# Moving convolution passes, weight loads and depthwise taps within fixed instruction queues

## The chip, the cores and the metric

The kernel runs on all 8 cores of one Trainium2 chip, each with its own tokens and the same weights, and no core talks to another. The time is the device time of the slowest core, in microseconds (us). Five engines of a core appear here, each with an instruction queue that it works off in order: TensorE (PE, with its weight loads as PEld), VectorE (DVE), ScalarE (ACT), GpSimd (POOL) and SyncE (SP). POOL and SP also issue DMA transfers.

## The reference, cut to what matters

Two layers over 8 prompts of 2048 positions and 128 samples of 4 new positions, model width 1024, both groups 1024 channels wide, in 8 heads of 128 channels:

```python
h = rmsnorm(x, norm_g)
a_val, a_gate, z_a, gb, gc, hb, z_b = jnp.split(h @ w_in, splits, axis=-1)
u = a_val * jax.nn.sigmoid(a_gate)                    # group A
ca, new_a = causal_dwconv(u, buf_a, conv_a_w)         # width 31
ca = head_layernorm(ca + conv_a_b, ln_a_g, ln_a_b)    # over the 128 channels of a head
y_a = jax.nn.silu(ca) * jax.nn.silu(z_a)
v = gc * hb                                           # group B
cb, new_b = causal_dwconv(v, buf_b, conv_b_w)         # width 3
y_b = gb * cb * jax.nn.silu(z_b)
x = x + jnp.concatenate([y_a, y_b], axis=-1) @ w_out
```

After the second layer a last RMSNorm follows. The last 30 rows of `u` and the last 2 of `v` are outputs too.

## The kernel before, in words

A core holds one prompt and 16 samples, 2112 tokens in five blocks: four of 424 and a last one (block 4) of 416, of which 64 are the samples'. Everything lies transposed, channels on the partitions. `x_sb` and the normalized `h_sb` stay on the chip. A layer is group A, head after head, and then group B, head after head; a head is five steps, one per block. Each output projection takes four heads: group A's first four in heads 4 and 5 of A, its last four in head 0 of B, B's in heads 3 and 7. `out_block` computes 8 row blocks of 4 matmuls, and DVE adds each to `x_sb` (L398).

There is no scheduler: the order in which the program calls `P.op` is each engine's order, and semaphores carry the dependences between engines. What is written earlier on an engine's queue runs earlier, and a waiting instruction holds all behind it.

**Group A.** A step projects gate, value and z (three groups of 8 matmuls, L332). ACT takes the tanh of the gate (L595), DVE makes `u` from it and the value (L609), ACT takes the SiLU of z (L623). The wide convolution then needs `u` shifted and spread over partitions: SP copies it with 4 DMAs a block (8 for block 4) into `rep` (L583, "the copies"). Three convolution passes serve a head, 32 small matmuls each (L447): one for blocks 0 and 1, one for blocks 2 and 3, one for block 4. `pipe(at, b)` is called at four points of step b (0: before the gate projection, 1: behind it, 2: behind the value projection, 3: behind the z projection) and puts the later stages in: the pass with DVE's two copies of its result (`cb`, L452), the mean-removing matmuls (L466, `st_mean`) with ACT's square, the variance matmul, `st_rstd` on ACT (Ln L494 and Exp L496, with an activation table loaded before and after), `st_tt` (DVE, L502), `st_silu` (ACT, L509) and `st_y` (DVE, L516). The pass for blocks 0 and 1 stands at step 3 of the head, that for blocks 2 and 3 at step 0 of the next head, that for block 4 at step 2 of the next head. The passes use PSUM banks 4 and 5 or 6 and 7; bank 4 and 5 are read last by `st_tt` of the pair before. Head 0 of B runs the last stages of A's head 7 in the same way. The samples' convolution runs on POOL after step 4 (`a_samp`, L425 to L434).

**Weights.** `wsl` has 10 slots of 128x1024. `w_load` issues the next loads on POOL's queue, as far as slots are free; `gate` makes a load wait for a writer of the named tile as well. `w_get` issues at once whatever of its slots has not been issued. `w_free` releases slots.

**Group B.** A step projects z, Bg, C and hb. ACT takes SiLU(z) (L714), DVE multiplies Bg in (L719), ACT copies C (L729), DVE multiplies C and hb into `v`, kept in `ubuf` (L740). The taps of a block need `v` of its neighbour, so `b_taps` of block b (L691, two or more L694, and the product into `y_sb`, L697) stands on DVE behind the product L740 of block b+1. The output projection of head 0 uses four PSUM banks in turn; all others use the eight.

## Time and profile before

| | |
|---|---|
| median of 3 runs | 1388.2 us (1383.68 to 1398.49) |
| the profiled execution, its own time | 1385.28 us |
| its span on the slowest core (core 2) | 1383.7 us |
| spans of the eight cores | 1363.4 to 1383.7 us |
| TensorE busy | 1216.2 us (88% of the span) |
| VectorE, ScalarE, GpSimd busy | 772.0, 500.5, 241.8 us |
| mean granted TensorE clock, core 2 | 0.963 |

A busy share is read against the span. TensorE's idle time stands in many short waits; a row of the view of waits names who ended them. The granted clock has two levels, 1.2 and 2.4 GHz, and stands as 0.50 and 1.00; a stretch at 0.50 costs up to half its length. Rows of the timeline give start, duration, engine, line, operation, tiles, and in brackets the idle time before and what ended it; equal instructions that follow each other are one row with their count.

### The profile page before, as it was taken

The page shows a single profiled execution, that of the slowest core. Times are in us where ns is not written, and L with a number is a line of the kernel's source. Part 1 is how long each engine was busy: PE and PEld are TensorE (multiplying, and loading weights), DVE is VectorE, ACT ScalarE, POOL GpSimd, SP SyncE. Part 2 cuts the span into 40 slices and gives each one's busy share as a digit, 9 for nine tenths or more (in the row PEclk, how much of TensorE's full clock was granted, in tenths as well). Part 3 has the DMA queues.
Part 4 walks back from the last instruction along what each step waited for, and adds up shares of the span by engine and source line. Part 5 has one row for each costly group of instructions (what it writes and reads, how often), then busy time and mean ns, then how long its engine had stood idle before and what let it go on. Part 6 is the DMA issues. An engine that isn't in the chain of part 4 may idle for free.

```text
span 1383.7 us, 22884 instructions; the slowest of 8 cores (1363.4 to 1383.7 us)
## 1 busy us (share of the span) xinstructions
PE 1216.2 (88%) x7706; PEld 638.7 (46%) x7706; DVE 772.0 (56%) x1470; ACT 500.5 (36%) x748; POOL 241.8 (17%) x341
## 2 busy tenths in 40 slices
PE   4788899989889989998878889989797999899983
PEld 1344455445445545554434445544453554455431
DVE  2643456435656675666833335644366566566676
ACT  4665634664211101113344555356531110011242
POOL 0233313333010000000003333323210100000000
PEclk9999999999999999999989999999999999999997
DMA  9855543775061132311254554266532320222127
GB/s 242 177 94 94 94 75 60 114 117 81 1 119 31 32 80 39 54 32 16 24 92 84 94 91 87 53 97 110 93 28 31 55 38 16 47 31 31 17 101 158
DMA packets 98753, 101.24 MB, mean 73 GB/s; under 512 B 34448, under 2 KB 79760, under 8 KB 98576
## 3 DMA queue, kind: packets, MB, share of 16 engines
q1 hardware_dynamic: 76800, 57.56, 21.2%
q0 software_dynamic: 20880, 37.89, 18.4%
q10 hardware_dynamic: 960, 4.34, 1.0%
q8 instruction: 64, 1.05, 0.4%
q14 instruction: 49, 0.40, 0.1%
HBM read 92.93 MB, written 13.37 MB: 77 GB/s over the span
## 4 chain that ended last, share of the span: by engine, by line
PE 65%; DVE 10%; DMA 8%; ACT 8%; issue 5%; SPq 2%; DVEq 0%; ACTq 0%
PE ps L332 58%; DMA rep<-ubuf 7%; PE ps L447 4%; DVE acc L694 2%; SPq L583 2%; ACT sq L351 2%; ACT L494 2%; PE ps L466 2%; DVE x_sb L398 1%; ACT rstd_t L494 1%; PE ps L340 1%; ACT rstd_t L496 1%; DMA x_sb<-xT 1%; DVE h_sb L376 1%; DVE x_sb L384 1%
## 5 line engine op out<-in xcount | busy, mean ns | idle before, releaser
L332 PE MATMUL ps<-h_sb,wsl 128*128 128x424 bf16 (+1 forms) x4400 | 824.9, 344 | 4.5 <-ACT sz_t L714 3.3
L332 PEld LDWEIGHTS ps<-h_sb,wsl 128*128 128x128 bf16 x4400 | 427.5, 98 | 371.3 <-issue 28.4
L332 PE MATMUL ps<-y_sb,wsl 128*128 128x424 bf16 (+1 forms) x1280 | 252.1, 357 | 41.8 <-DVE x_sb L398 18.2
L398 DVE TENSOR_TENSOR x_sb<-x_sb,ps 128x424 f32<-128x424 f32 (+1 forms) x320 | 183.8, 591 | 58.4 <-PE ps L332 38.0
L332 PEld LDWEIGHTS ps<-y_sb,wsl 128*128 128x128 bf16 x1280 | 128.1, 101 | 162.1 <-issue 70.3
L314 POOL DMA_DIRECT2D wsl<-w_in_r x112 | 60.1, 540 | 785.3 <-PE ps L332 611.9
L609 DVE SCALAR_TENSOR_TENSOR ubuf<-th_t,ps 128x424 bf16<-128x424 f32 (+1 forms) x80 | 46.4, 581 | 166.3 <-PE ps L332 136.4
L714 ACT ACTIVATE sz_t<-ps 128x424 f32<-128x424 f32 (+1 forms) x80 | 41.8, 522 | 266.0 <-PE ps L332 266.0
L729 ACT ACTIVATE th_t<-ps 128x424 f32<-128x424 f32 (+1 forms) x80 | 41.7, 522 | 248.7 <-PE ps L332 243.6
L447 PE MATMUL ps<-rep,wc 128*32 128x424 bf16 (+1 forms) x1536 | 75.2, 343 | 60.3 <-DMA rep<-ubuf 36.8
L740 DVE TENSOR_TENSOR ubuf<-ps,th_t 128x424 bf16<-128x424 f32 (+1 forms) x80 | 46.6, 582 | 127.6 <-PE ps L332 127.6
L694 DVE SCALAR_TENSOR_TENSOR acc<-ubuf,cw_b_sb,acc 128x424 f32<-128x424 bf16 (+2 forms) x176 | 106.6, 606 | 19.1 <-DVE acc L694 0.9
L595 ACT ACTIVATE th_t<-ps 128x424 f32<-128x424 f32 (+1 forms) x80 | 41.6, 520 | 186.5 <-PE ps L332 167.3
L431 POOL TENSOR_TENSOR sq<-sq 128x480 f32<-128x480 f32 (+3 forms) x128 | 94.6, 739 | 18.7 <-POOL sq L431 0.4
L452 DVE CAST cb<-ps 128x424 bf16<-128x424 f32 (+1 forms) x96 | 47.1, 508 | 76.3 <-PE ps L447 74.5
L447 PEld LDWEIGHTS ps<-rep,wc 128*32 128x32 bf16 x1536 | 39.3, 102 | 94.2 <-issue 84.7
L502 DVE SCALAR_TENSOR_TENSOR tt_t<-ps,cbias,rstd_t 128x424 f32<-128x424 f32 (+1 forms) x80 | 49.4, 651 | 41.2 <-ACT rstd_t L496 41.2
L719 DVE TENSOR_TENSOR sz_t<-ps,sz_t 128x424 f32<-128x424 f32 (+1 forms) x80 | 47.3, 592 | 38.8 <-PE ps L332 30.5
L376 DVE SCALAR_TENSOR_TENSOR h_sb<-x_sb,vecs_sb,rstd_t 128x424 bf16<-128x424 f32 (+1 forms) x80 | 47.4, 651 | 33.9 <-ACT rstd_t L369 33.9
L425 POOL TENSOR_TENSOR sq<-usam,hista 128x992 f32<-128x992 bf16 x32 | 59.3, 1854 | 37.0 <-DVE oa_t L609 34.7
L358 PE MATMUL ps<-sq,ones_s 128*128 128x424 bf16 (+1 forms) x120 | 33.1, 376 | 35.8 <-ACT sq L351 33.7
L351 ACT ACTIVATE sq<-x_sb 128x848 bf16<-128x848 f32 (+1 forms) x60 | 50.8, 899 | 32.1 <-DVE x_sb L398 22.6
(51 smaller groups left out, 725.8 us busy)
## 6 DMA issues: line engine op xcount, KB each, us to landing
wsl<-w_in_r POOLq DMA_DIRECT2D x112, 256.0 KB, 5.0
rep<-ubuf SPq DMA_DIRECT2D x256, 109.0 KB, 3.9
wsl<-w_out_r POOLq DMA_DIRECT2D x32, 256.0 KB, 4.9
x_sb<-xT SPq DMA_DIRECT2D x16, 424.0 KB, 14.8
y_fm<-x_sb SPq DMA_DIRECT2D x16, 424.0 KB, 2.7
rep<-ubuf SPq DMA_DIRECT2D x128, 47.0 KB, 2.2
hista<-hist_a SPq DMA_DIRECT2D x16, 255.5 KB, 4.4
oa_copy<-sa_orig ACTq DMA_DIRECT2D x2, 1664.0 KB, 9.8
```

The lines of the kernel that those rows point to most:

```text
L314: P.op("pool", (lambda e, i=i, s=s: e.dma_start(out=wsl[:, s, :], in_=wseq[i])), reads=list(gate), writes=[w_r[s]], chan=ch_w[s], name=f"w ...
L332: ins = e.matmul(bank(bk, n), lhsT=l_, rhs=r_, start=(i == 0), stop=(i == len(pairs) - 1))
L351: P.op("act", (lambda e, s=s, kp=kp: e.activation(out=sq[:, s, :, 0:n], in_=x_sb[:, 2 * kp:2 * kp + 2, c0:c0 + n], func=AF.Square)), reads ...
L376: P.op("dve", (lambda e, k=k: e.scalar_tensor_tensor(out=h_sb[:, k, c0:c0 + n], in0=x_sb[:, k, c0:c0 + n], scalar=vecs[:, gcol0 + k:gcol0 ...
L398: P.op("dve", (lambda e, bk=bk, m=m: e.tensor_tensor(out=x_sb[:, m, c0:c0 + n], in0=x_sb[:, m, c0:c0 + n], in1=bank(bk, n), op=ALU.add)), ...
L425: P.op("pool", (lambda e: e.tensor_tensor(out=prod[:, :, :], in0=win(e), in1=hista[:, UHN:UHN + WA].unsqueeze(2).broadcast_to([128, WA, 32 ...
L431: P.op("pool", (lambda e, n=n, h=h: e.tensor_tensor(out=prod[:, 0:n - h, :], in0=prod[:, 0:n - h, :], in1=prod[:, h:n, :], op=ALU.add)), r ...
L447: ins = e.matmul(psum[32 * q:32 * q + 32, banks[h], 0:n], lhsT=wc[:, ms, NM * t + m, :], rhs=rep[:, rp, t, off:off + n], start=(m == 0), s ...
L452: P.op("dve", (lambda e, h=h: e.tensor_copy(cb[:, h, 0:n], bank(banks[h], n))), reads=[bank_r[banks[h]]], writes=[cb_r[h]])
L502: P.op("dve", (lambda e: e.scalar_tensor_tensor(out=tt_t[:, it, 0:n], in0=bank(bd, n), scalar=cbc, in1=s["rstd"], op0=ALU.add, op1=ALU.mult)),
L694: P.op("dve", (lambda e, o=o, v=v, wcol=wcol: e.scalar_tensor_tensor(out=o, in0=v, scalar=wcol, in1=o, op0=ALU.mult, op1=ALU.add)), reads= ...
L719: P.op("dve", (lambda e: e.tensor_tensor(out=sz_t[:, isz, 0:n], in0=bank(bgb, n), in1=sz_t[:, isz, 0:n], op=ALU.mult)), reads=[bank_r[bgb] ...
```

## The change

- **Passes.** In `pipe`, each convolution pass and DVE's copies of its result move from point 0 to point 1 of the same step, behind the gate projection. `st_mean` moves from points 1 and 2 to points 2 and 3. `st_y` and the single block's `st_tt` stay at point 0.
- **Ln and Exp.** At step 4 ACT does the pair's Ln and Exp, and then the single block's Ln and Exp; before, both Ln came first.
- **Weight loads in group A.** Instead of one load in each step, there are two in step 2 (behind `u` of block 2), one in step 3 where a slot is free, and one in step 4 (behind the tanh). At the start fewer loads are issued at once.
- **Group B.** The taps of blocks 1 and 3 move forward in the next step, between the products L719 and L740. In head 0 the taps of blocks 0, 2 and 4 move behind the adds of the output projection, and its rotation has six or eight banks.

```diff
@@ -520,50 +520,53 @@
     cur = {}
 
     def pipe(at, b):
+        single = [cur["s"]] if "s" in cur else []
+        tail = b == 3 and single and not q_conv and "g" not in cur
         if at == 0:
-            gp = None
-            if q_conv and q_conv[0]["at"] == b:
-                gp = cur["g"] = q_conv.pop(0)
-                st_conv(gp, (6, 7) if b == 2 else (4, 5))
             if b % 2 == 0:
                 while q_y:
                     st_y(q_y.pop(0))
-            if b == 0 and "s" in cur:
-                st_tt(cur["s"])
-            if b == 3 and "s" in cur and gp is None:
-                st_var_mm(cur["s"], 7)
-                st_rstd([], [cur["s"]])
-        gp = cur.get("g")
-        if at == 1:
-            if b == 3 and "s" in cur and gp is not None:
-                st_var_mm(cur["s"], 7)
-            if b in (0, 2, 3) and gp is not None:
-                st_mean(gp, 0)
-            if b == 2 and gp is not None:
-                cur["s"] = cur.pop("g")["sts"][0]
-            if b == 0 and "s" in cur:
-                st_silu(cur["s"])
-            if b in (1, 4) and gp is not None:
-                for i, s in enumerate(gp["sts"]):
+            if b == 0 and single:
+                st_tt(single[0])
+            if tail:
+                st_var_mm(single[0], 7)
+                st_rstd([], single)
+        elif at == 1:
+            if b == 3 and single and not tail:
+                st_var_mm(single[0], 7)
+            if b in (1, 4) and "g" in cur:
+                pair = cur["g"]["sts"]
+                for i, s in enumerate(pair):
                     st_var_mm(s, (6 if b == 1 else 2) + i)
-                st_rstd(gp["sts"], [cur["s"]] if b == 4 and "s" in cur else [])
-        if at == 2:
-            if b in (0, 3) and gp is not None:
-                st_mean(gp, 1)
-            if b == 0 and "s" in cur:
+                st_rstd(pair, [])
+                if b == 4 and single:
+                    st_rstd([], single)
+            if q_conv and q_conv[0]["at"] == b:
+                cur["g"] = q_conv.pop(0)
+                st_conv(cur["g"], (6, 7) if b == 2 else (4, 5))
+            if b == 0 and single:
+                st_silu(single[0])
+        elif at == 2:
+            if b in (0, 2, 3) and "g" in cur:
+                st_mean(cur["g"], 0)
+                if b == 2:
+                    cur["s"] = cur.pop("g")["sts"][0]
+            if b == 0 and single:
                 st_y(cur.pop("s"))
-            if b in (1, 4) and gp is not None:
-                for s in gp["sts"]:
+            if b in (1, 4) and "g" in cur:
+                for s in cur["g"]["sts"]:
                     st_tt(s)
-            if b == 3 and gp is None and "s" in cur:
-                st_tt(cur["s"])
-        if at == 3:
-            if b in (1, 4) and gp is not None:
+            if tail:
+                st_tt(single[0])
+        else:
+            if b in (0, 3) and "g" in cur:
+                st_mean(cur["g"], 1)
+            if b in (1, 4) and "g" in cur:
                 for s in cur.pop("g")["sts"]:
                     st_silu(s)
                     q_y.append(s)
-            if b == 3 and gp is None and "s" in cur:
-                st_silu(cur["s"])
+            if tail:
+                st_silu(single[0])
                 q_y.append(cur.pop("s"))
 
     def a_copy(st):
@@ -646,12 +649,15 @@
         pipe(3, b)
         if b == NB - 1:
             w_free(2)
-            w_load(1)
+            w_load(1, gate=[th_r[st["th"]]])
             a_samp(0)
             a_samp(1)
             w_free(1)
         else:
-            w_load(1, gate=[th_r[st["th"]]])
+            if b == 2:
+                w_load(2, gate=[u_r[2]])
+            elif b == 3:
+                w_load(1, gate=[th_r[st["th"]]])
 
     def a_finish(l):
         P.op("dve", (lambda e: e.tensor_scalar_mul(out=oa_t[:], in0=oa_t[:], scalar1=0.5)), reads=oa_r, writes=oa_r)
@@ -663,6 +669,10 @@
              reads=[histb_r], writes=[vh_r])
 
     b_pend = []
+
+    def b_flush():
+        while b_pend:
+            b_taps(b_pend.pop(0))()
 
     def b_taps(st):
         l, j, b, isz = st
@@ -720,6 +730,8 @@
              reads=[bank_r[bgb], sz_r[isz]], writes=[sz_r[isz]])
         if g is not None:
             pipe(2, b)
+        if b_pend and b_pend[0][2] % 2:
+            b_flush()
         if mid is not None:
             mid()
         if g is None:
@@ -744,14 +756,11 @@
             gate(vsam[:, VHN:], npr, n, [vs_r])
             gate(ob_t[:, j, 0:1], HQ - 1, HQ, [ob_r[j]])
             gate(ob_t[:, j, 1:], npr - 1, n, [ob_r[j]])
-        for st in b_pend:
-            b_taps(st)()
-        b_pend.clear()
-        st = (l, j, b, isz)
-        if not last:
-            b_pend.append(st)
-            return None
-        return b_taps(st)
+        if g is None:
+            b_flush()
+        b_pend.append((l, j, b, isz))
+        if last and g is None:
+            b_flush()
 
     def b_finish(l):
         P.op("sp", (lambda e: e.dma_start(out=ob_p[:, l], in_=ob_t[:, :, 0:WB - 1])), reads=ob_r, chan=ch_ob)
@@ -761,7 +770,7 @@
     w_load(1)
     w_load(2, gate=[x_r[1][0]])
     P.op("pool", (lambda e: e.dma_start(out=um[:], in_=um_d)), writes=[um_r], chan=ch_c[5])
-    w_load(NW - 3, gate=[x_r[7][NB - 1]])
+    w_load(2, gate=[x_r[7][NB - 1]])
 
     def first_head():
         slots = w_get(3)
@@ -816,6 +825,7 @@
              reads=[bank_r[7]], writes=[cbias_r])
         evac(2)
         evac(3)
+        w_load(2, gate=[u_r[3]])
         a_hist(0, 0)
 
         def pipe4(at, b):
@@ -844,6 +854,7 @@
             elif at == 2:
                 st_y(s)
 
+    b0_rot = ((2, 3, 6, 7, 0, 1), (0, 1, 4, 5, 6, 7, 2, 3), (2, 3, 4, 5, 0, 1), (0, 1, 4, 5, 2, 3), (2, 3, 4, 5, 6, 7, 0, 1))
     out_rot = ((0, 2, 3, 1), (1, 0, 2, 3), (3, 1, 0, 2), (0, 3, 2, 1), (2, 3, 1, 0))
     for l in range(DEPTH):
         for j in range(8):
@@ -908,19 +919,20 @@
             for b in range(NB):
                 if j == 0:
                     g = 8 * NB + b
-                    write_y = b_step(l, j, b, slots[0:4], g)
+                    b_step(l, j, b, slots[0:4], g)
                     if b == NB - 1:
                         w_free(4)
                     w_load(4)
-                    ob = Rot([2, 3, 0, 1] if g % 2 == 0 else [0, 1, 2, 3])
-                    out_block(b, slots[4:8], ob.next)
+                    out_block(b, slots[4:8], Rot(b0_rot[b]).next)
+                    if b % 2:
+                        b_taps(b_pend.pop(0))()
+                    elif b == NB - 1:
+                        b_flush()
                 else:
-                    write_y = b_step(l, j, b, slots[0:4], mid=(lambda: out_norm(b - 2)) if outs and b >= 2 else None)
+                    b_step(l, j, b, slots[0:4], mid=(lambda: out_norm(b - 2)) if outs and b >= 2 else None)
                     if b == NB - 1:
                         w_free(4)
                     w_load(4)
-                if write_y is not None:
-                    write_y()
             if outs and j:
                 out_norm(NB - 2)
                 out_norm(NB - 1)
```

On DVE, in group A from step 4 of a head (its two `st_tt`) to step 2 of the next, the rows before (`cb` are the copies of a pass, `y_sb` the finished products):

```order
L502 SCALAR_TENSOR_TENSOR tt_t<-ps,cbias,rstd_t 128x424 x2
L452 CAST cb<-ps 128x424 x2
L516 TENSOR_TENSOR y_sb<-tt_t,sz_t 128x424 x2
L502 SCALAR_TENSOR_TENSOR tt_t<-ps,cbias,rstd_t 128x416
L609 SCALAR_TENSOR_TENSOR ubuf<-th_t,ps 128x424
L516 TENSOR_TENSOR y_sb<-tt_t,sz_t 128x416
L609 SCALAR_TENSOR_TENSOR ubuf<-th_t,ps 128x424
L502 SCALAR_TENSOR_TENSOR tt_t<-ps,cbias,rstd_t 128x424 x2
L452 CAST cb<-ps 128x176 x2
L516 TENSOR_TENSOR y_sb<-tt_t,sz_t 128x424 x2
```

and now:

```order
L502 SCALAR_TENSOR_TENSOR tt_t<-ps,cbias,rstd_t 128x424 x2
L516 TENSOR_TENSOR y_sb<-tt_t,sz_t 128x424 x2
L502 SCALAR_TENSOR_TENSOR tt_t<-ps,cbias,rstd_t 128x416
L452 CAST cb<-ps 128x424 x2
L612 SCALAR_TENSOR_TENSOR ubuf<-th_t,ps 128x424
L516 TENSOR_TENSOR y_sb<-tt_t,sz_t 128x416
L612 SCALAR_TENSOR_TENSOR ubuf<-th_t,ps 128x424
L502 SCALAR_TENSOR_TENSOR tt_t<-ps,cbias,rstd_t 128x424 x2
L516 TENSOR_TENSOR y_sb<-tt_t,sz_t 128x424 x2
L452 CAST cb<-ps 128x176 x2
```

The copies of both passes now stand behind the two products of the pair, and in step 0 behind the single block's `st_tt` as well; before they stood ahead of them.

On POOL, from the second half of the samples' convolution of the last head of group A in layer 0 into group B, before:

```order
L425 TENSOR_TENSOR sq<-usam,hista 128x992
L431 TENSOR_TENSOR sq<-sq 128x480
L431 TENSOR_TENSOR sq<-sq 128x256
L431 TENSOR_TENSOR sq<-sq 128x128
L431 TENSOR_TENSOR sq<-sq 128x64
L434 TENSOR_TENSOR cbs<-sq 128x32
L314 DMA wsl<-w_in_r 128x1024 x12
L314 DMA wsl<-w_out_r 128x1024 x4
```

and now:

```order
L425 TENSOR_TENSOR sq<-usam,hista 128x992
L431 TENSOR_TENSOR sq<-sq 128x480
L431 TENSOR_TENSOR sq<-sq 128x256
L431 TENSOR_TENSOR sq<-sq 128x128
L431 TENSOR_TENSOR sq<-sq 128x64
L434 TENSOR_TENSOR cbs<-sq 128x32
L314 DMA wsl<-w_out_r 128x1024
L314 DMA wsl<-w_in_r 128x1024 x12
```

One load of `w_out_r`, the fourth of the four that the first output projection of group B waits for, now stands behind the samples' convolution; before, all four were ahead of it.

On DVE, in step 4 of group B's head 3 (`acc` holds the taps' sums, `x_sb` the adds of the output projection of block 2), before:

```order
L719 TENSOR_TENSOR sz_t<-ps,sz_t 128x416
L398 TENSOR_TENSOR x_sb<-x_sb,ps 128x424 x8
L740 TENSOR_TENSOR ubuf<-ps,th_t 128x2x176
L740 TENSOR_TENSOR vsam<-ps,th_t 128x64
L740 TENSOR_TENSOR ob_t<-ps,th_t 128x1
L740 TENSOR_TENSOR ob_t<-ps,th_t 128x65
L691 TENSOR_SCALAR acc<-ubuf,cw_b_sb 128x424
L694 SCALAR_TENSOR_TENSOR acc<-ubuf,cw_b_sb,acc 128x424 x2
L697 TENSOR_TENSOR y_sb<-acc,sz_t 128x424
```

and now:

```order
L729 TENSOR_TENSOR sz_t<-ps,sz_t 128x416
L701 TENSOR_SCALAR acc<-ubuf,cw_b_sb 128x424
L704 SCALAR_TENSOR_TENSOR acc<-ubuf,cw_b_sb,acc 128x424 x2
L707 TENSOR_TENSOR y_sb<-acc,sz_t 128x424
L398 TENSOR_TENSOR x_sb<-x_sb,ps 128x424 x8
L752 TENSOR_TENSOR ubuf<-ps,th_t 128x2x176
L752 TENSOR_TENSOR vsam<-ps,th_t 128x64
L752 TENSOR_TENSOR ob_t<-ps,th_t 128x1
L752 TENSOR_TENSOR ob_t<-ps,th_t 128x65
```

The taps of block 3 moved ahead of the adds and of the products of block 4.

## Rows read from the trace of the kernel before

**Rows 1.** Who waited for whom, TensorE: total us, times, longest us.
```profile
PE ps L447 <- DMA rep<-ubuf: 36.8, 13, 5.1
...
PE ps L447 <- DVE tt_t L502: 20.1, 11, 1.9
PE ps L332 <- DVE x_sb L398: 18.2, 8, 4.7
...
PE ps L332 <- DVE y_sb L697: 16.6, 9, 3.9
...
PE ps L466 <- DVE cb L452: 6.2, 12, 0.8
```

**Rows 2.** Stretches at half clock after waits, group A: us, busy, PEclk; sum of nine.
```profile
121.20:124.60 3.40, 3.33 (x34) 1.43 (x35) 0.80 (x2) 0.00 (x0) 0.00 (x0) 0.50 0.96 133
...
sum 36.70, PE 36.63 PEld 15.14 DVE 11.53 ACT 0.00 POOL 2.93; mean PE 4.07 PEld 1.68 DVE 1.28 ACT 0.00 POOL 0.33
```

**Rows 3.** The same of group B, four stretches.
```profile
sum 19.21, PE 19.21 PEld 8.17 DVE 13.63 ACT 0.00 POOL 0.00; mean PE 4.80 PEld 2.04 DVE 3.41 ACT 0.00 POOL 0.00
```

**Rows 4.** TensorE's timeline, 131 to 140 us: start, us, work, [idle before].
```profile
131.00 0.52 PE L332 MATMUL ps<-d,ones_v 128*128 128x424 bf16 x2
131.36 2.98 PE L332 MATMUL ps<-h_sb,wsl 128*128 128x416 bf16 x16
136.09 1.62 PE L447 MATMUL ps<-rep,wc 128*32 128x424 bf16 x32 [1.75 <-DVE tt_t L502]
137.64 1.61 PE L332 MATMUL ps<-h_sb,wsl 128*128 128x424 bf16 x8
```

**Rows 5.** ScalarE's timeline, same stretch.
```profile
131.80 1.28 ACT L494 ACT_TABLE_LOAD   x1
133.09 1.28 ACT L494 ACTIVATE rstd_t<-ps 128x848 f32<-128x848 f32 x2
134.26 1.35 ACT L496 ACTIVATE rstd_t<-rstd_t 128x848 f32<-128x848 f32 x2
135.63 1.28 ACT L623 ACT_TABLE_LOAD   x1
...
137.34 1.36 ACT L509 ACTIVATE tt_t<-tt_t,vecs_sb 128x424 f32<-128x424 f32 x2
```

**Rows 6.** VectorE's timeline, same stretch.
```profile
137.11 1.32 DVE L452 CAST cb<-ps 128x424 bf16<-128x424 f32 x2 [0.60 <-PE ps L447]
138.34 1.27 DVE L516 TENSOR_TENSOR y_sb<-tt_t,sz_t 128x424 bf16<-128x424 f32 x2
139.53 0.64 DVE L502 SCALAR_TENSOR_TENSOR tt_t<-ps,cbias,rstd_t 128x416 f32<-128x416 f32 x1
```

**Rows 7.** DMA issues, 141.9 to 144.2 us: count, KB, median us to landing.
```profile
rep<-ubuf SPq DMA_DIRECT2D x4, 109.0 KB, 3.6
```

**Rows 8.** DMA issues, 146.8 to 149.2 us.
```profile
rep<-ubuf SPq DMA_DIRECT2D x4, 109.0 KB, 6.0
```

**Rows 9.** TensorE's timeline, end of group A, layer 0.
```profile
321.23 0.52 PE L332 MATMUL ps<-d,ones_v 128*128 128x424 bf16 x2
...
334.43 5.90 PE L332 MATMUL ps<-y_sb,wsl 128*128 128x424 bf16 x32
```

**Rows 10.** GpSimd's timeline, same stretch.
```profile
335.92 0.25 POOL L434 TENSOR_TENSOR cbs<-sq 128x32 bf16<-128x32 f32 x1
336.48 1.12 POOL L314 DMA_DIRECT2D wsl<-w_in_r  x2 [0.31 <-issue]
```

**Rows 11.** DMA issues, 336 to 338 us.
```profile
wsl<-w_in_r POOLq DMA_DIRECT2D x2, 256.0 KB, 6.5
```

**Rows 12.** TensorE's timeline, group B head 3, layer 0.
```profile
474.14 5.89 PE L332 MATMUL ps<-y_sb,wsl 128*128 128x424 bf16 x32 [1.08 <-DVE y_sb L697]
...
511.32 1.93 PE L332 MATMUL ps<-y_sb,wsl 128*128 128x424 bf16 x5 [3.88 <-DVE y_sb L697]
```

**Rows 13.** VectorE's timeline, group B head 7, block 4.
```profile
659.28 0.59 DVE L398 TENSOR_TENSOR x_sb<-x_sb,ps 128x424 f32<-128x424 f32 x1 [3.39 <-PE ps L332]
```

## The prediction

> **What bounds the kernel now.** TensorE is busy 88% of the span on the page, so time can come only from its idle stretches and from those at the lower clock. I read the view of waits first, for TensorE [rows 1]. Three of its rows belong to group A: the convolution pass waits for its copies (36.8 us in 13 waits) or for the tt product that still reads its banks (20.1 us in 11), and the mean matmul waits for the copies of the pass's result (6.2 us in 12), together 63.1 us. Two belong to output projections of group B: 18.2 us for the adds to x, 16.6 us for products that are not written yet. Then I asked for the granted clock behind these waits. In group A nine stretches of 36.70 us in all run at 0.50, that is 1.2 GHz [rows 2]; each begins at or in one of the 13 copy waits, and none follows a tt wait of 1.9 us or less. At half clock they cost up to 18.4 us. Group B has four such stretches behind its longest waits, 19.21 us in all [rows 3], so up to 9.6 us.
>
> **Group A: passes behind the gate projection.** Zero of all times is the end of the gate projection of block 4, at 131.00 us [rows 4]. From there TensorE has the variance matmuls (0.36 us to the next row) and two projections (2.98 us for 16 matmuls, so 1.45 each with the overlap), then waits 1.75 us and runs the pass, 1.55 us from its start to that of the next projection. ScalarE meanwhile loads a table, does two Ln and two Exp, loads a table back, and ends the pair's SiLU at 137.34 + 1.36 = 138.70, so at +7.7 [rows 5]. VectorE's two products follow from 138.34, and the single block's tt runs 139.53 to 140.17, so it ends at +9.2 [rows 6]. All of ScalarE's chain is work without gaps; the new order cannot shorten it.
>
> In the changed order of step 0 TensorE comes to the pass at 0.36 + 2.9 + 1.45 = +4.7; the banks are read out by about +5.3, and the second half of the pass needs the second bank only 0.8 us in. So the wait for tt is gone. The pass and the value projection take it to +7.7, where the mean matmul now stands. It needs the two copies of the pass's result, and these now stand behind both products and the single tt on VectorE. Those end at +9.2, and 0.4 us later still: with the pair's Ln and Exp first, the pair's Exp waits for its Ln instead of running behind the other Ln (133.09 to 134.26 is 1.17 us for two Ln; I estimate 0.4 us more for the whole chain). Two copies of 0.6 us follow (1.32 us with TensorE's pace in [rows 6]), so the mean starts at about +10.9. The new wait is 3.2 us, in the 13 places where a pass of step 0 follows without an output projection in between. Both ends: 1.75 us as now if the products were early, 4 us if the copies come at the slower pace.
>
> Step 2 in the same way: the chain has no single block's Ln and Exp there (0.65 us less), so the products end at +7.9 behind the end of block 1's gate projection; two short copies (176 of 424 columns) give +8.5. TensorE comes there at 0.36 + 2.9 + 1.45 + 0.7 + 1.45 = +6.9. That is 1.6 us, in 12 heads, where 0.5 us is waited now.
>
> The copies: those issued with nothing beside them land after 3.6 us [rows 7], those behind two weight loads after 6.0 us [rows 8]. With no load between a head's end and its step 2, and the pass 1.45 us later, I take the wait at step 3 as gone, but for about 2.5 us in head 0 of layer 1, where the steps are short. The two loads now delay the copies of block 2, which have three steps left.
>
> So group A waits 13 x 3.2 + 12 x 1.6 + 2.5 = 63.3 us where it waits 63.1 now: **zero**. The lower clock followed nine of 13 copy waits, and I count the same for the 13 new waits of 3.2 us: zero again.
>
> The Trainium skill, "DMA: Bandwidth & Descriptors", section "Queues, rings and completion order", says that each DMA engine takes turns between the queues, packet by packet; by that, a load moved to step 2 slows other copies as much as it slowed these. The difference between rows 7 and 8 agrees; what it would make of the time is a rival below.
>
> The Trainium skill, "ScalarE: Activation LUTs", section "What ACT_TABLE_LOAD costs", puts about 1.38 us of drain behind each 1.28 us table load; by it both new waits would be 2.8 us longer, an estimate of 70 us more over 25 places. The trace has 1.28 us for the load and the first Ln 1.29 us behind its start [rows 5], so the sum goes by the rows.
>
> **Group A: the load that comes too late.** With fewer loads per head, the last of the four output weights is not issued before group B asks for it, and it then stands on GpSimd's queue behind the samples' convolution. The last gate projection ends at 321.23 and the first output projection starts at 334.43 without a wait, at +13.2 [rows 9]. GpSimd is done with the samples at 335.92 + 0.25, and issues its next load at 336.48, at +15.3 [rows 10]; two loads there take 6.5 us to land [rows 11]. A load with none ahead of it should land sooner, and not before the smaller copies with nothing beside them (3.6 us); I take 5.5: the projection starts at +20.8, 7.5 us later than now, of which 1.4 us is the step-0 wait counted above. With a stretch at half clock behind it (mean 4.07 us in [rows 2], so 2.0 us) this costs 8.1 us, in two layers **+16**. Ends: +9 (3.6 us to land, no lower clock) and +19 (6.5 us).
>
> **Group B.** In head 0 the adds stand ahead of the taps and have six or eight banks, so the 18.2 us go. In its step 2 the copies of the last pass come behind one block's taps and two products: a new mean wait of about 1.5 us in each layer, +3. At heads 3 and 7 the taps of blocks 1 and 3 are done a projection earlier; this takes away the waits in front of the projections of blocks 1 and 3, such as the 3.88 us, but not those of blocks 0 and 2, at most 1.08 us each in three places [rows 12]. So at least 13.4 of the 16.6 us go. What covers the moved taps: at head 7, VectorE, busy without a break behind block 4, sits idle 3.39 us ahead of the adds where the taps now stand [rows 13]; elsewhere the gap between the two products. Without that cover they would hold the product of block 4, and the adds. With the waits, the stretches at half clock go, 9.6 us at most. Sum: -18.2 + 3 - 13.4 - 9.6 = **-38**. Ends: -25 (no clock regained, 1.5 us left in each place of head 0) and -42.
>
> At the very start fewer loads stand beside the first copies, and the two loads behind block 3 stand beside the next; I take zero, between -3 and +3.
>
> **Sum.** 0 - 38 + 16 = -22 us on an execution of 1385.3 us gives 1363; the median lies 2.9 us above it, so 1366.
>
> **Rivals.**
> 1. *VectorE's order costs nothing.* The products are ready earlier than I work out, and all 63.1 us and the 18.4 us of clock go. The late load then stalls longer by 3.2 us a layer. -81.5 - 38 + 22 = -97, so 1291; with half of it, 1330. For it: step 0 has three points until the mean. Against: ScalarE's chain has no gap in it. 0.16.
> 2. *The late load is hidden*, because the step-0 wait and the copies push the projection back as far: 1350. Against: 7.5 us is twice the wait. 0.10.
> 3. *The loads slow the copies of blocks 2 and 3 instead*, and the pass of step 0 waits for them. Two loads beside copies cost 2.4 us; beyond the 3.2 us that the products make it wait anyway about 1.4 us is left at 13 places, +18: 1384. This is what the page's rule would do. For: the loads now stand right beside the copies of block 2. Against: the copies of block 3 come a step later. 0.10.
> 4. *Slower: the waits of step 0 and 2 pull the clock down each time.* 25 waits, each with 2.0 us lost, are 51 us for 18.4 now, +33: with the rest 1399. It decides if a wait of 1.6 us is enough to lower the clock. Against: the tt waits are as long, and nothing followed them. With the step-0 wait at 4 us as well, 1409. 0.10.
>
> My forecast has 0.54, with a range of its own from 1350 to 1384.
>
> **Numbers.** A measurement of this kernel can tell about 1% from no change: 1374 and 1402. Faster: 0.54 x 0.7 + 0.16 + 0.10 = 0.64, and I take 0.60, since the sum rests on two terms of opposite sign. Slower: 0.10. Same: 0.30. The range goes from 1325, where half of rival 1 is left out, to 1398, which leaves out rival 4.
>
> **What would show it.** The pass's rows "<-DMA rep" and "<-DVE tt_t" shrink to a few us; the mean matmul's row "<-DVE cb" grows from 6.2 to about 60 us, with single waits near 3.2 and 1.6. The first output projection of group B waits 5 to 7 us for a weight load, twice. The rows of adds and products fall below 4 us. If the mean's row stays below 20 us, the forecast is wrong to the slow side; if the copies' row stays above 20, or the clock falls behind waits below 2 us, to the fast side.

## The result, and the profile after

The changed kernel takes 1362.11 us (median; 1360.83 to 1365.98), the kernel before 1386.63 us beside it: ratio 0.9835, 95% interval 0.9803 to 0.9867, so 22.9 us less (18 to 27). The prediction was 1366 us, a sum of -22 us. The spans of the eight cores are 1351.9 to 1359.8 us, and the mean granted clock of the slowest core rose from 0.963 to 0.973. Ratios and their intervals leave disturbed executions out; some medians below include them, so a ratio decides where the two differ.

First the view of waits of the changed kernel, TensorE on the slowest core (total us, times, longest us), which answers to [rows 1]:

```profile
PE ps L466 <- DVE cb L452: 45.8, 25, 2.9
...
PE ps L447 <- DMA rep<-ubuf: 13.5, 4, 7.0
PE ps L332 <- ACT sz_t L626: 11.8, 6, 3.8
PE ps L332 <- DMA wsl<-w_out_r: 5.6, 2, 3.2
PE ps L447 <- DVE tt_t L502: 4.8, 5, 2.5
...
PE ps L332 <- DVE y_sb L707: 2.7, 3, 1.0
...
PE ps L332 <- DVE x_sb L398: 0.2, 1, 0.2
```

The three rows of group A sum to 64.1 us (45.8 + 13.5 + 4.8), where they were 63.1; in the mean of the eight cores they are 58.8 us and were 65.7. Most of the wait has only changed its name. The two rows of group B fell from 34.8 to 2.9 us. Two things are new: the wait for the load of the output weights, which was foreseen, and waits of up to 3.8 us for a SiLU, which were not.

How the exchange looks at one step 0, which answers to [rows 4, 6]: TensorE's timeline of the changed kernel (start, us, work, idle before), and below it VectorE's.

```profile
133.82 0.52 PE L332 MATMUL ps<-d,ones_v 128*128 128x424 bf16 x2
134.18 4.46 PE L332 MATMUL ps<-h_sb,wsl 128*128 128x416 bf16 x24
140.08 1.62 PE L447 MATMUL ps<-rep,wc 128*32 128x424 bf16 x32 [1.45 <-DVE tt_t L502]
141.63 1.61 PE L332 MATMUL ps<-h_sb,wsl 128*128 128x424 bf16 x8
145.63 0.86 PE L466 MATMUL ps<-cb,um_sb 128*128 128x424 bf16 x2 [2.39 <-DVE cb L452]
```

```profile
136.84 0.41 DVE L416 TENSOR_SCALAR usam<-hista 128x480 bf16<-128x480 f32 x1 [5.56 <-DMA hista<-hist_a]
...
139.28 1.22 DVE L502 SCALAR_TENSOR_TENSOR tt_t<-ps,cbias,rstd_t 128x424 f32<-128x424 f32 x2
141.39 2.52 DVE L516 TENSOR_TENSOR y_sb<-tt_t,sz_t 128x424 bf16<-128x424 f32 x2 [0.89 <-ACT tt_t L509]
143.83 0.64 DVE L502 SCALAR_TENSOR_TENSOR tt_t<-ps,cbias,rstd_t 128x416 f32<-128x416 f32 x1
144.39 1.09 DVE L452 CAST cb<-ps 128x424 bf16<-128x424 f32 x2
```

The pass ends at 141.70, and its result could be copied then; VectorE first does two products and a tt, and the copies end at 145.48. TensorE waits 2.39 us for them, and so the copies are waited for in group A instead of the transfers.

The start of group B in layer 0, which answers to [rows 9, 10]: TensorE's timeline, ScalarE's row that it waits for, and GpSimd's.

```profile
329.78 2.27 PE L332 MATMUL ps<-h_sb,wsl 128*128 128x416 bf16 x12
335.76 2.31 PE L332 MATMUL ps<-h_sb,wsl 128*128 128x424 bf16 x8 [3.71 <-ACT sz_t L626]
...
348.88 3.55 PE L332 MATMUL ps<-y_sb,wsl 128*128 128x424 bf16 x13 [3.22 <-DMA wsl<-w_out_r]
```

```profile
335.10 0.52 ACT L626 ACTIVATE sz_t<-ps 128x416 f32<-128x416 f32 x1
```

```profile
343.10 0.41 POOL L434 TENSOR_TENSOR cbs<-sq 128x32 bf16<-128x32 f32 x1
343.65 0.59 POOL L314 DMA_DIRECT2D wsl<-w_out_r  x1
```

The fourth output weight is issued behind the samples' convolution, as foreseen, lands after 5.2 us (348.88 - 343.65) and holds the first output projection. The 3.71 us ahead of it are a row that the prediction's sum did not have: group B's first z goes into bank 0, which still holds z of group A's last block until ScalarE's SiLU at 335.10 has read it. Before, the convolution pass stood between the two.

The granted clock behind two of these waits (us, PE, PEld, DVE, ACT and POOL busy, PEclk, DMA share, GB/s), as in [rows 2]:

```profile
145.34:148.75 3.41, 3.12 (x9) 1.31 (x10) 2.24 (x3) 0.61 (x1) 3.15 (x2) 0.50 0.33 86
336.48:339.89 3.41, 3.41 (x29) 1.34 (x31) 3.38 (x5) 1.53 (x3) 2.80 (x4) 0.50 0.58 110
```

Both run at 0.50, that is 1.2 GHz. Counted over all eight cores, a stretch at 0.50 begins at 17 of the 21 waits for the copies that last 2.5 us or more, at 19 of the 43 from 2.0 to 2.5 us, and at one of the 133 between 1 and 2 us (the one such wait in each core's start is left out).

### The profile page after: what moved, and what is told of

It is laid out like the page before. It is cut to its first block, busy times and chain, and to the rows that moved or that the text cites. A ratio compares the mean times of both kernels' runs of the same rounds, so it can differ in the third digit from the quotient of the medians.

```text
span 1359.8 us, 22925 instructions; the slowest of 8 cores (1351.9 to 1359.8 us)
## 1 busy us (share of the span) xinstructions
PE 1204.9 (89%) x7706; PEld 632.0 (46%) x7706; DVE 770.2 (57%) x1470; ACT 504.2 (37%) x748; POOL 240.1 (18%) x341
## 4 chain that ended last, share of the span: by engine, by line
PE 66%; ACT 10%; DVE 6%; DMA 6%; issue 6%; SPq 3%; POOL 1%; DVEq 0%; ACTq 0%; POOLq 0%
PE ps L332 60%; SPq L586 3%; DMA rep<-ubuf 3%; ACT sq L351 2%; PE ps L447 2%; PE ps L466 2%; DMA hista<-hist_a 2%; ACT L494 2%; ACT rstd_t L494 1%; DVE cb L452 1%; ACT tt_t L509 1%; DMA x_sb<-xT 1%; ACT L626 1%; POOL sq L431 1%; PE ps L358 1%
## 5 line engine op out<-in xcount | busy, mean ns | idle before, releaser
L332 PE MATMUL ps<-y_sb,wsl 128*128 128x424 bf16 (+1 forms) x1280 | 242.2, 348 | 16.4 <-DMA wsl<-w_out_r 5.6
L398 DVE TENSOR_TENSOR x_sb<-x_sb,ps 128x424 f32<-128x424 f32 (+1 forms) x320 | 180.6, 590 | 50.6 <-PE ps L332 33.9
L704 DVE SCALAR_TENSOR_TENSOR acc<-ubuf,cw_b_sb,acc 128x424 f32<-128x424 bf16 (+2 forms) x176 | 106.5, 605 | 19.1 <-DVE acc L701 0.9
L612 DVE SCALAR_TENSOR_TENSOR ubuf<-th_t,ps 128x424 bf16<-128x424 f32 (+1 forms) x80 | 45.9, 576 | 101.2 <-PE ps L332 81.7
L474 ACT ACTIVATE d<-ps,cbias 128x424 bf16<-128x424 f32 (+1 forms) x80 | 48.8, 610 | 114.7 <-PE ps L466 88.6
L452 DVE CAST cb<-ps 128x424 bf16<-128x424 f32 (+1 forms) x96 | 46.2, 505 | 76.9 <-PE ps L447 75.4
L447 PE MATMUL ps<-rep,wc 128*32 128x424 bf16 (+1 forms) x1536 | 68.6, 322 | 18.9 <-DMA rep<-ubuf 13.5
L466 PE MATMUL ps<-cb,um_sb 128*128 128x424 bf16 (+1 forms) x192 | 42.5, 318 | 45.8 <-DVE cb L452 45.8
L516 DVE TENSOR_TENSOR y_sb<-tt_t,sz_t 128x424 bf16<-128x424 f32 (+1 forms) x80 | 59.2, 754 | 36.4 <-ACT tt_t L509 35.9
L502 DVE SCALAR_TENSOR_TENSOR tt_t<-ps,cbias,rstd_t 128x424 f32<-128x424 f32 (+1 forms) x80 | 49.4, 651 | 34.4 <-ACT rstd_t L496 34.4
```

What stands on the lines that cost most here:

```text
L332: ins = e.matmul(bank(bk, n), lhsT=l_, rhs=r_, start=(i == 0), stop=(i == len(pairs) - 1))
L398: P.op("dve", (lambda e, bk=bk, m=m: e.tensor_tensor(out=x_sb[:, m, c0:c0 + n], in0=x_sb[:, m, c0:c0 + n], in1=bank(bk, n), op=ALU.add)), ...
L447: ins = e.matmul(psum[32 * q:32 * q + 32, banks[h], 0:n], lhsT=wc[:, ms, NM * t + m, :], rhs=rep[:, rp, t, off:off + n], start=(m == 0), s ...
L452: P.op("dve", (lambda e, h=h: e.tensor_copy(cb[:, h, 0:n], bank(banks[h], n))), reads=[bank_r[banks[h]]], writes=[cb_r[h]])
L466: ins = e.matmul(psum[:, bd, c:c + n], lhsT=um[:, 2 * h + p, :], rhs=cb[:, h, 0:n], start=(h == 0 and c == 0), stop=(h == 1), skip_group_c ...
L474: P.op("act", (lambda e: e.activation(out=d2[:, i2, 0:nb], in_=bank(bd, nb), func=AF.Square, bias=cbc)), reads=[bank_r[bd], cbias_r], writ ...
```

## The experiments

Differences between kernels are placed with this table: how much longer or shorter than before each part is, in us, mean over the eight cores of the profiled executions, both layers added. "Start" ends with the third convolution pass, at about 82 us. "Start of B" runs from the end of group A's last gate projection to the first output projection; head 0 ends with its last output projection.

| | start | group A | start of B | head 0 | heads 1 to 3 | heads 4 to 7 | end | sum |
|---|---|---|---|---|---|---|---|---|
| changed kernel | +2.8 | -6.1 | +14.1 | -16.3 | -13.6 | -4.7 | +2.3 | -21.6 |
| group B alone (f4) | -0.6 | -3.0 | -0.4 | -17.4 | -13.6 | -5.2 | -0.7 | -40.9 |
| passes and Ln alone (f3) | -0.4 | -4.1 | +6.1 | -0.9 | -0.1 | -0.5 | +2.3 | +2.3 |
| loads alone (f5) | +2.6 | -18.5 | +13.7 | +4.9 | -0.5 | -1.1 | -0.9 | +0.2 |
| changed, old loads (e5) | -0.4 | -4.7 | +6.0 | -19.2 | -13.3 | -3.2 | -0.8 | -35.6 |
| copies first, kept (g1) | 0.0 | -45.9 | +2.1 | -19.1 | -13.1 | -4.1 | +0.5 | -79.7 |

**Group B alone.** The kernel before with the moved taps and the banks, and nothing else; run twice.

```diff
+        if b_pend and b_pend[0][2] % 2:
+            b_flush()
...
-                    ob = Rot([2, 3, 0, 1] if g % 2 == 0 else [0, 1, 2, 3])
-                    out_block(b, slots[4:8], ob.next)
+                    out_block(b, slots[4:8], Rot(b0_rot[b]).next)
+                    if b % 2:
+                        b_taps(b_pend.pop(0))()
```

> The kernel before with group B's part of the change alone (taps moved, more banks in head 0); passes, Ln and Exp, and weight loads as before. Theory: by the stages of the two traces group B gained 32 us, and here step 2 of head 0 has no new wait for the copies of the pass, 3 us: 1387 - 32 to 35 = 1352 to 1355 us, that is, faster than the whole change. Rival: the gain in group B needs the earlier products of the new pass order; then 1365 to 1380 us.

Two executions of it count, 1343.15 and 1342.72 us, too few for a ratio. So it ran again:

> The kernel before with group B's part of the change alone, as in e3_group_b_only, for a ratio with its interval. Theory (group B gives 43 us by itself, and the passes with their loads then cost 18 us of it): ratio 0.967 to 0.972, 1342 to 1348 us. Rival (e3_group_b_only had two lucky runs and the parts add up to the change by the prediction's -38): ratio 0.975.

Ratio 0.9726 (0.9683 to 0.9768), which is -37.9 us (-44 to -32). That lies between the two expectations of the run, and on the prediction's -38; the two runs' mean spans are 43.2 and 40.9 us shorter. The view of waits of the second run, TensorE:

```profile
PE ps L447 <- DMA rep<-ubuf: 39.3, 12, 5.6
...
PE ps L447 <- DVE tt_t L502: 22.9, 12, 2.2
PE ps L466 <- DVE cb L452: 9.5, 14, 2.1
...
PE ps L332 <- DVE y_sb L701: 2.7, 3, 1.1
...
PE ps L332 <- DVE x_sb L398: 0.5, 2, 0.2
```

Group A's waits still carry the old names (71.7 us in its three rows, 63.1 on the core shown before), and group B's two rows are gone (3.2 us left of 34.8). This part alone is worth more than the whole change.

**Four banks.** The changed kernel with the old rotation in head 0.

```diff
-                    out_block(b, slots[4:8], Rot(b0_rot[b]).next)
+                    out_block(b, slots[4:8], Rot([2, 3, 0, 1] if g % 2 == 0 else [0, 1, 2, 3]).next)
```

> The changed kernel with the four banks of the kernel before for the output projection in group B's head 0; the taps stay behind the adds. Theory (the order of VectorE's work took the waits for the adds away; an add takes 0.59 us, a row block of four matmuls 0.74 us, so four banks follow each other without a wait): 1361 to 1365, and waits for x_sb under 4 us. Rival (the banks took them away): the 18 us come back in part, 1370 to 1380.

1361.25 us, ratio 0.9836 (0.9814 to 0.9858), so the same as the change. Its row of the adds:

```profile
PE ps L332 <- DVE x_sb L398: 0.2, 1, 0.2
```

So the added banks gave nothing, and of group B's edits in head 0 the new place of the taps is left to have given its part.

**Passes and Ln alone.** The kernel before with the new `pipe`.

```diff
-            if q_conv and q_conv[0]["at"] == b:
-                gp = cur["g"] = q_conv.pop(0)
-                st_conv(gp, (6, 7) if b == 2 else (4, 5))
             if b % 2 == 0:
                 while q_y:
                     st_y(q_y.pop(0))
...
+            if q_conv and q_conv[0]["at"] == b:
+                cur["g"] = q_conv.pop(0)
+                st_conv(cur["g"], (6, 7) if b == 2 else (4, 5))
```

> The kernel before with nothing but the convolution passes behind the gate projection and the pair's Ln and Exp first. Theory (the prediction's term: waits for the DMA copies are exchanged for waits for VectorE's copies, one for one, and the shared bank adds 3 us a layer): 0 to +6 us beside the kernel before, ratio 1.000 to 1.005. Rival 1 (the passes alone are a gain, hidden in the full change by the loads): ratio below 0.993. Rival 2 (without the later loads the passes lose more, since copies and loads then share the queues in every step): ratio above 1.010.

Ratio 1.0011 (0.9976 to 1.0046), +1.5 us. View of waits, TensorE:

```profile
PE ps L466 <- DVE cb L452: 42.6, 23, 2.7
...
PE ps L332 <- ACT sz_t L626: 11.2, 6, 3.7
PE ps L447 <- DMA rep<-ubuf: 10.1, 3, 5.1
...
PE ps L447 <- DVE tt_t L502: 2.2, 7, 0.6
```

The part after which the change is named gives the waits other names (42.6 + 10.1 + 2.2 = 54.9 us, where 63.1 stood), and at the start of group B it adds 6.1 us in the two layers, where TensorE waits for the SiLU of z. By its interval its time is zero (-3 to +6 us), as the prediction's sum had it.

**Loads alone, and the change without them.**

```diff
+            if b == 2:
+                w_load(2, gate=[u_r[2]])
+            elif b == 3:
+                w_load(1, gate=[th_r[st["th"]]])
-            w_load(1, gate=[th_r[st["th"]]])
```

> The kernel before with nothing but the weight loads of the changed kernel. Theory (the loads come too late for the first steps and for the output projection in group B's head 0): +11 us, ratio 1.006 to 1.010. Rival 1 (in the old group B the adds hold that projection anyway, 18.2 us of waits for them, so a late load is hidden there): ratio 1.000 to 1.003. Rival 2 (two loads in step 2 slow the copies ahead of a pass that stands before the gate projection): ratio above 1.013.

> The changed kernel with the weight loads issued as before (one in each step of group A, all at the start). Theory: two loads again stand right ahead of block 1's copies, which land 2 to 4 us later; the pass, one projection later than before, waits 1 to 2 us at step 3 of each head and 5 us in layer 1, about 15 to 20 us in all with the clock, while the late load's 7 us a layer go: 1362 + 18 - 10 = about 1370 us. Rival: the gate projection alone covers the copies, and only the late load's cost goes: 1350 to 1354 us.

Loads alone: ratio 1.008 (1.0029 to 1.013), +11.1 us, but its cores differ (spans 1366.2 to 1391.2 us), and their mean is not longer. TensorE's waits on its slowest core:

```profile
PE ps L447 <- DVE tt_t L502: 29.4, 9, 5.2
PE ps L447 <- DMA rep<-ubuf: 28.6, 6, 8.8
PE ps L332 <- DVE x_sb L398: 18.0, 8, 4.8
...
PE ps L332 <- DMA wsl<-w_out_r: 8.8, 2, 5.1
```

The late output weight is not hidden behind the adds' 18.0 us: the table has +13.7 at the start of group B and +4.9 in head 0. In the old order the loads also shorten the copies' row (36.8 to 28.6 us), and group A is 18.5 us shorter in the mean; why that differs from core to core stays open.

In the changed order they bring nothing of that. The change with the old loads takes 1350.92 us, ratio 0.9726 (0.9686 to 0.9765): 11 us faster than the change by the medians, 14.0 by the mean spans, 15 by the ratios. The expectation that the copies' waits come back fell: they are 13.1 us in 5 waits there and 13.5 in 4 here. The gate projection alone covers the copies.

**The load issued earlier.** In step 4 of the last head the changed kernel issues two loads ahead of the samples' convolution.

```diff
-            w_load(1, gate=[th_r[st["th"]]])
+            w_load(2 if st["j"] == 7 else 1, gate=[th_r[st["th"]]])
```

> The changed kernel with one more weight load issued in step 4 of group A's last head, ahead of the samples' convolution, so that no load of the first output projection of group B stands behind it. Theory: the waits for that load (3.2 and 2.4 us) and the two stretches at half clock behind them go, about 3 to 4 us a layer: 1354 to 1356 us; the 3.7 us in which TensorE waits for the SiLU of z at the start of group B stay. Rival: something else is late at the same place (the copies of the last pass, or the adds), and nothing moves: 1361 to 1363 us.

1359.03 us, ratio 0.9772 (0.971 to 0.9833): by the interval alone this could be either. The mean span is 9.8 us shorter than the change's, by the table's parts the start of group B is 6.8 us longer than before (14.1 in the change) and head 0 19.0 us shorter (16.3), and TensorE's timeline shows the wait for the weight gone, and the other one left:

```profile
333.88 2.81 PE L332 MATMUL ps<-h_sb,wsl 128*128 128x424 bf16 x8 [3.77 <-ACT sz_t L626]
...
343.61 5.90 PE L332 MATMUL ps<-y_sb,wsl 128*128 128x424 bf16 x32
```

**Another bank for z.** The change with the old loads and bank 3 for z of group A's last block.

```diff
-                "banks": ((2, 3, 1), (0, 2, 3), (1, 0, 2), (3, 1, 2), (0, 1, 0))[b]}
+                "banks": ((2, 3, 1), (0, 2, 3), (1, 0, 2), (3, 1, 2), (0, 1, 3 if j == 7 else 0))[b]}
```

> The changed kernel with the weight loads of the kernel before, and z of group A's very last block on another bank. Theory (the wait of 3.7 us at the start of group B in each layer is only the shared bank): 2 x 3.7 less what waits next, 1350.9 - 6 = 1345 us. Rival (the projection that follows waits for VectorE or ScalarE anyway, so the wait moves): 1350 to 1352.

Ratio 0.9753 (0.9683 to 0.9823) beside 0.9726 without it: no gain, the rival. TensorE's timeline at the start of group B:

```profile
329.12 3.00 PE L332 MATMUL ps<-h_sb,wsl 128*128 128x416 bf16 x16 [1.18 <-ACT rstd_t L494]
...
338.17 0.52 PE L466 MATMUL ps<-cb,um_sb 128*128 128x424 bf16 x2 [2.96 <-DVE cb L452]
```

The wait of 3.7 us became 1.18 us for a bank that the Ln reads, and 2.96 us for the pass's copies. The start of group B is 4.6 us longer than before, 6.0 without this edit: the bank holds little by itself, since ScalarE's and VectorE's chain is late there.

**Both Ln first.** The changed kernel with the old order of Ln and Exp.

```diff
-                st_rstd(pair, [])
-                if b == 4 and single:
-                    st_rstd([], single)
+                st_rstd(pair, single if b == 4 else [])
```

> The changed kernel with both Ln of step 4 first again, as in the kernel before. Theory (the prediction's term: the pair's Exp waits for its own Ln, 0.4 us on the chain that ends in the wait of step 0, in 13 places): -5 us beside the changed kernel, 1357 us, and TensorE's waits of step 0 for the copies 0.4 us shorter each. Rival (the pair's Exp no longer stands behind the single block's Ln, so the pair's products come earlier in the change and the old order costs): 1364 to 1367.

1356.25 us, ratio 0.9797 (0.9772 to 0.9822), -5.4 us beside the 0.9836 of the four-bank kernel, which was timed with it and is as fast as the change. The row of the copies:

```profile
PE ps L466 <- DVE cb L452: 43.1, 27, 2.4
```

The longest wait is 0.5 us shorter (2.9 to 2.4), and in the mean of the eight cores the row is 41.9 us, 46.7 in the four-bank kernel. The two intervals overlap a little; the size is that of the prediction's term, 0.4 us in 13 places, 5.2 us.

**Copies first.** If VectorE's order makes the wait, the copies ahead of the products must take it away, and that is rival 1's gain. In the first of three versions VectorE does the copies, then the single block's tt, then the products.

```diff
         if at == 0:
-            if b % 2 == 0:
-                while q_y:
-                    st_y(q_y.pop(0))
-            if b == 0 and single:
-                st_tt(single[0])
...
                 st_conv(cur["g"], (6, 7) if b == 2 else (4, 5))
+            if b == 0 and single:
+                st_tt(single[0])
+            if b % 2 == 0:
+                while q_y:
+                    st_y(q_y.pop(0))
```

> The changed kernel with VectorE's order alone put right: in steps 0 and 2 the two copies of the pass's result come first, then the single block's tt, then the pair's products; TensorE's order is that of the changed kernel. Theory: the mean matmul's 45.8 us of waiting come from VectorE's order, so they fall below 10 us, the stretches at half clock behind them (about 20 us long in all, 10 us lost) go too, and the time is 1362 - 36 - 10 = about 1315 us. Rival: ScalarE's chain (two table loads, Ln, Exp, SiLU) is what limits the step, and the wait only moves on, to u, to the variance or to the pass; then 1345 to 1362 us.

1323.67 us, ratio 0.9524 (0.9469 to 0.9579), 43 us below the change by the ratios. The wait for the copies is all but gone, as the theory had it:

```profile
PE ps L466 <- DVE cb L452: 2.0, 3, 1.4
```

Here one product of each pair reads a tt that is already overwritten by the single block's, and the products of group A's last head read z's that group B has overwritten; the work is the same. The second version puts the products ahead of the single tt, and adds the old loads and the bank (the last head's products still read group B's z, other than the expectation says):

> The changed kernel with three edits together: at point 1 VectorE does the copies of the pass first, then the pair's two products, then the single block's product with rstd (in this order no tile is written while it is still to be read); the weight loads of the kernel before; and the SiLU of z of group A's very last block on another PSUM bank, so that group B's first projection does not wait for it. Theory (TensorE's waits for the copies in group A are VectorE's order alone, the loads cost 11 us, the bank 3 us a layer): 1324 - 11 - 6 = 1307 us, range 1300 to 1313. Rival (with the products behind the copies another wait, for the products' buffers or for tt_t, takes part of it back): 1318 to 1325.

1304.47 us, ratio 0.9414 (0.9369 to 0.946): theory. The third keeps the last head's products where they were, so it computes what the reference does:

```diff
         if at == 0:
-            if b % 2 == 0:
+            if "B" in cur and b % 2 == 0:
                 while q_y:
                     st_y(q_y.pop(0))
-            if b == 0 and single:
-                st_tt(single[0])
...
                 st_conv(cur["g"], (6, 7) if b == 2 else (4, 5))
+            if b % 2 == 0:
+                while q_y:
+                    st_y(q_y.pop(0))
             if b == 0 and single:
+                st_tt(single[0])
                 st_silu(single[0])
```

> As f1_combined, but in group B's head 0 the products of group A's last head stay at point 0, ahead of ScalarE's new SiLU of z that would overwrite what they read; so every tile is read before it is written and the output is the reference's. Theory (the order on VectorE in group A's own heads is what counts; two passes a layer keep the products ahead of the copies): 1304.5 us for f1_combined and up to 2 us more for each of the four passes in group B's head 0, 1304 to 1313, taken 1308. Rival (part of the gain of f1_combined came from the products that did not wait for the right tile): 1318 or more.

Ratio 0.9424 (0.9395 to 0.9453), -79.8 us: faster than both kernels, with a profiled span of 1301.9 us. Its waits, and step 0 of one head on TensorE and on VectorE:

```profile
PE ps L447 <- DMA rep<-ubuf: 20.4, 13, 5.2
PE ps L466 <- DVE cb L452: 6.6, 4, 2.9
...
PE ps L447 <- DVE tt_t L502: 1.4, 5, 0.3
```

```profile
131.67 1.62 PE L447 MATMUL ps<-rep,wc 128*32 128x424 bf16 x32 [0.18 <-issue]
133.22 1.61 PE L332 MATMUL ps<-h_sb,wsl 128*128 128x424 bf16 x8
134.66 0.52 PE L466 MATMUL ps<-cb,um_sb 128*128 128x424 bf16 x2
```

```profile
132.69 1.32 DVE L452 CAST cb<-ps 128x424 bf16<-128x424 f32 x2 [0.70 <-PE ps L447]
134.25 1.23 DVE L516 TENSOR_TENSOR y_sb<-tt_t,sz_t 128x424 bf16<-128x424 f32 x2 [0.25 <-ACT tt_t L509]
```

The copies follow the pass at once, the mean matmul waits for nothing, and the products still come in time. Group A's three rows are 28.4 us, and the mean clock of the slowest core is 0.983.

## Why the prediction was right, by its own steps

**Passes: zero.** Right: 63.3 us of waits were worked out, 64.1 stand in the trace, and the part alone gives +1.5 us (in the table, 4.5 us less up to the end of group A and 6.1 more at the start of B). Its pieces were off, and that they cancel is luck. The copies of the pass cost 45.8 and not 60 us: in step 0 nine places wait 2.1 to 2.9 us, where 13 were taken at 3.2, one more waits 1.4 us and the others do not wait; in step 2 it is 1.3 to 1.8 us where 1.6 were taken. The transfers cost 13.5 and not 2.5 us. And the tt wait, "gone", is 4.8 us: TensorE comes to the pass at +4.8 (134.18 + 4.46 - 133.82; predicted +4.7), but the tt are late. VectorE stood 5.56 us for the samples' history, a transfer that the prediction never looked at.

**Clock: zero.** Right in the sum: group A and the start of group B together stand at 0.50 for 33.7 us before and 31.0 after (mean of the eight cores). But nine stretches a core were counted for the new waits, and 4.5 begin there (36 at the 64 waits of 2 us or more). Hardly any begins at the waits of step 2, so rival 4's condition (1.6 us is enough) did not come; it was put at 0.10. The mean clock rose by 0.010, most of it in group B, where the time at 0.50 fell from 35.0 to 13.4 us.

**Late load: +16.** The step is right and its size was not: the late load itself costs 10 to 11 us. Of the 14.1 us at the start of group B, 8.1 go with the old loads (14.1 - 6.0) and 7.3 with one load issued earlier (14.1 - 6.8); in head 0, where the stretch at half clock behind it stands, 2.9 and 2.7 go with it (-16.3 against -19.2 and -19.0). The waits for the weight itself are 3.2 and 2.4 us and not 5 to 7, since TensorE now comes to it later. That the sum still held is in part luck. All the loads together cost 11 to 15 us, 3.2 of them at the very start (2.8 against -0.4). And 6.0 us at the start of group B, which the sum had at nothing, are the passes': they left nothing between two uses of bank 0 and brought the chain of ScalarE and VectorE onto the path.

**Very start: zero between -3 and +3.** It is +2.8 us, and the loads', since it is -0.4 without them.

**Group B: -38.** Right: -37.9 alone. Head 0 gives 17.4 us (predicted 18.2 less 3, and clock), heads 1 to 7 give 18.8, and the time at 0.50 falls from 35.0 to 7.7 us (mean of the eight cores). That six or eight banks matter was wrong, they give nothing.

**The rivals.** Rival 1 failed in the change for the reason given, that the products stand ahead of the copies. Its price was too high: it took all 81.5 us of group A's waits and clock, and without the late load its sum would have been 1388.2 - 81.5 - 38 = 1269. With the copies first and without the late load 1305 (0.9424 x 1384.87) came out: group A gave 45.9 us, and 28.4 us of its waits and 9.0 of its 33.3 us at 0.50 are still there. Rival 2 did not come: the start of group B is 14.1 us longer. Rival 3 came in two places: there the pass of step 0 waits 0.4 and 1.5 us for its transfers, where 18 us were put on it.

**Loads and copies.** "Two loads beside copies cost 2.4 us" was weighed only for the convolution's copies. The larger price was on the history of the samples. DMA issues of the changed kernel at 126 us, and of the change with the old loads at the same place (count, KB, us to landing), and VectorE's wait in the changed kernel:

```profile
hista<-hist_a SPq DMA_DIRECT2D x1, 255.5 KB, 9.8
```

```profile
hista<-hist_a SPq DMA_DIRECT2D x1, 255.5 KB, 3.8
```

```profile
DVE usam L416 <- DMA hista<-hist_a: 44.8, 12, 6.3
```

It was 7.0 us in 5 waits before. The Trainium skill, "DMA: Bandwidth & Descriptors", section "Queues, rings and completion order", says that an engine takes turns between its queues, packet by packet; the 9.8 us beside three weight loads and 3.8 us without them agree. This place is one of the slowest: over the eight cores all 128 loads of the history in the changed kernel stand beside two to four weight loads and land after 7.4 us in the median, and with the old loads 80 of the 128 stand beside none and land after 3.7. Of this kernel's time it cost little: with the old loads group A is no shorter (-4.7 against -6.1), as the products and copies are waited for there anyway.

## What to carry to other kernels

Moving a consumer later on one engine helps only as far as the engine behind it gets to the work earlier too: follow the instruction to the next queue and count what stands ahead of it there. Here a move that gave nothing became 42 us when two copies went ahead of two products that nobody was waiting for yet. And whoever moves loads must list every other transfer that is issued beside their new place, and who waits for it.

## What the runs showed of the hardware

VectorE's products (L516), which read two tiles from SBUF, take 0.60 us when GpSimd computes nothing beside them; where one of GpSimd's samples' instructions covers over half of them they take 0.78 us in the mean, and up to 1.59 us (changed kernel, eight cores, 272 and 239 of the 424-column ones). The two at 141.39 above take 2.52 us instead of the 1.27 of [rows 6]. The tt (L502) and the copies (L452), which read PSUM and at most one tile of SBUF, stay at 0.65 and 0.58 to 0.60 us beside the same instructions. The Trainium skill, "SBUF — State Buffer", section "Who interferes with whom", says that a VectorE instruction with two inputs from SBUF contends with a GpSimd instruction that reads SBUF, and one with a single SBUF input outside its 2-port modes does not; the trace agrees. GpSimd's samples' instructions stand beside nearly all the products of step 0 (424 columns wide, 224 on eight cores) in the kernel before too, so the late history did not bring them there: a product takes 0.74 us in the mean before, 0.77 in the changed kernel and 0.66 with the old loads. The 2.52 us above are one of ten pairs out of 112 that take over 2 us in the changed kernel.
